# The last layer norm of a decoder step, with the samples left in four row groups

**Profile.** How to read it: one execution, slowest core, us unless ns; L and a number is a source line. 1 busy time by engine, 2 the same in 40 slices (tenths; PEclk the granted TensorE clock), 3 DMA queues, 4 the chain that set the end, 5 groups by cost and what they waited for, 6 DMA issues and landing times.

```text
span 1446.7 us, 33863 instructions
## 1 busy us (share of the span) xinstructions
PE 1227.6 (85%) x13196; PEld 684.5 (47%) x13197; DVE 423.2 (29%) x920; ACT 320.6 (22%) x630; POOL 248.1 (17%) x541
## 2 busy tenths in 40 slices
PE   8997788998895998999988879788797887978873
PEld 6785556786473554444444324343242432424321
DVE  3334443124247322223222212122121221212215
ACT  0024445213216121211212111121111211112114
POOL 2000000000013231222222112121122211222112
PEclk9999899999996999999999899898998999989896
DMA  9416259342887799989899999999999999999994
GB/s 304 146 63 236 88 207 321 117 146 100 274 296 287 308 415 383 392 348 418 363 418 419 418 418 417 418 419 418 417 417 418 419 418 417 417 418 418 419 417 172
DMA packets 117500, 481.73 MB, mean 333 GB/s; under 512 B 8042, under 2 KB 40978, under 8 KB 84466
## 3 DMA queue, kind: packets, MB, share of 16 engines
q1 hardware_dynamic: 115682, 475.50, 82.8%
q0 software_dynamic: 1728, 5.53, 1.1%
q10 hardware_dynamic: 48, 0.13, 0.0%
HBM read 475.49 MB, written 5.64 MB: 333 GB/s over the span
## 4 chain that ended last, share of the span: by engine, by line
PE 36%; DMA 24%; SPq 16%; DVE 5%; issue 4%; ACT 2%; DVEq 0%; POOL 0%; ACTq 0%; POOLq 0%
DMA ring<-in_w_down 14%; PE bank L1068 13%; SPq L1163 11%; PE bank L534 8%; DMA area<-in_w_down 8%; PE bank L1091 6%; SPq L1161 4%; PE bank L524 2%; DVE area L2310 2%; DMA ring<-in_w_gu 2%; ACT area L1421 1%; PE bank L543 1%; PE bank L866 1%; PE bank L697 1%; DMA ring<-in_cache_mem_v 1%
## 5 line engine op out<-in xcount | busy, mean ns | idle before, releaser
L1068 PE MATMUL bank<-ring,area 128*32 128x512 f32 x2192 | 286.7, 654 | 62.4 <-DMA ring<-in_w_gu 62.4
L2321 DVE TENSOR_SCALAR area<-bank 128x256 f32<-128x256 f32 x51 | 21.6, 424 | 715.6 <-PE bank L1068 715.6
L1421 ACT ACTIVATE area<-bank 128x256 f32<-128x256 f32 (+5 forms) x303 | 124.5, 445 | 456.7 <-PE bank L1091 203.3
L1068 PEld LDWEIGHTS bank<-ring,area 128*32 128x32 f32 x2192 | 70.3, 113 | 246.4 <-DMA ring<-in_w_gu 137.1
L1068 PE MATMUL bank<-area 128*32 128x512 f32 x1072 | 140.9, 651 | 31.2 <-DMA area<-in_w_gu 31.2
L534 PE MATMUL bank<-ring 128*128 128x288 f32 x640 | 158.4, 410 | 3.7 <-DMA ring<-in_w_in 1.4
L1091 PE MATMUL bank<-ring,area 128*32 128x256 f32 x2240 | 132.6, 381 | 21.1 <-DMA ring<-in_w_down 14.0
L2310 DVE TENSOR_TENSOR area<-area,bank 128x512 f32<-128x512 f32 (+1 forms) x255 | 143.5, 625 | 5.2 <-PE bank L1007 5.2
L534 PEld LDWEIGHTS bank<-ring 128*128 128x128 f32 x640 | 122.3, 192 | 38.6 <-DVE ring L2042 1.8
L1785 ACT ACTIVATE area<-area 128x256 f32<-128x256 f32 x51 | 21.3, 417 | 466.9 <-DVE area L2321 466.9
L1375 POOL TENSOR_SCALAR area<-consts,area 128x128 f32<-128x128 f32 x156 | 122.6, 796 | 11.1 <-POOL area L1371 11.1
(11 more groups left out here) (235 smaller groups left out, 1119.2 us busy)
## 6 DMA issues: line engine op xcount, KB each, us to landing
ring<-in_w_gu SPq DMA_DIRECT2D x170, 1024.0 KB, 19.0
ring<-in_w_down SPq DMA_DIRECT2D x88, 1024.0 KB, 22.1
area<-in_w_gu SPq DMA_DIRECT2D x86, 1024.0 KB, 19.9
area<-in_w_down SPq DMA_DIRECT2D x40, 1024.0 KB, 22.2
ring<-in_w_in SPq DMA_DIRECT2D x12, 1024.0 KB, 9.8
ring<-in_w_mkv SPq DMA_DIRECT2D x8, 1024.0 KB, 10.8
ring<-in_cache_k SPq DMA_DIRECT2D x16, 512.0 KB, 5.5
ring<-in_cache_v SPq DMA_DIRECT2D x16, 512.0 KB, 6.2
```

The costliest lines, as they stand in the source:

```text
L1068: last = pe.matmul(bank[1][CAP * j:CAP * j + CAP, :], xgT[:, k, :], quarter(w, j), start=False, stop=(k == KB - 1))
L1421: return act.activation(out, in_, ACT.Copy, scale=scale)
```

**Old kernel.**

| what | value |
|---|---|
| median of 3 runs | 1451.13 us (1447.48 to 1451.43) |
| the profiled execution, its own time | 1448.48 us |
| span of its profile | 1446.7 us |
| PE busy | 1227.6 us (85%) |
| DVE busy | 423.2 us (29%) |
| ACT busy | 320.6 us (22%) |
| HBM read | 475.49 MB, 333 GB/s over the span |
| last piece of w_down landed | 1421.25 us |
| ACT table loads after 1422 us | 6, of 1.28 us each |
| store of 512 KB of y_prompt, issue to landing | 2.6 us |

**Computes.**

```python
def layer_norm(x, g, b):
    xf = x.astype(F32)
    xc = xf - jnp.mean(xf, axis=-1, keepdims=True)
    var = jnp.mean(xc * xc, axis=-1, keepdims=True)
    return (xc * lax.rsqrt(var + LN_EPS) * g + b).astype(x.dtype)

...
        tok = jnp.concatenate([xp.reshape(n_tok_p, d), xs.reshape(n_dec * dec_len, d)], axis=0)
        ffn = moe_ffn(tok, w_router[l], b_router[l], w_gu[l], b_gu[l], w_down[l], b_down[l])
        tok = layer_norm(DEEPNORM_ALPHA * tok + ffn, ln3_g[l], ln3_b[l])
        xp = tok[:n_tok_p].reshape(n_seq, seq_len, d)
        xs = tok[n_tok_p:].reshape(n_dec, dec_len, d)
```

**Patch.** The samples stay folded. A product with a constant matrix `group_mean`, which is built before the experts, averages mean and mean square over the four row groups. Their gains and biases are loaded folded as well (`ln3_s`, eight small loads), and four small stores write the samples. The root is a square root on ScalarE of a reciprocal from VectorE. The sample addition is done first instead of last. The first chunk's left half gets gain and bias on GpSimd, its right half on VectorE; the second chunk gets subtraction, scale, gain and bias by two `scalar_tensor_tensor` on VectorE. The diff, without the declarations of two semaphores:

```diff
@@ -229,7 +229,8 @@
 
         tokn = area[:, 0:3072].bitcast(BF16).rearrange("p (s c n) -> p s c n", s=3, c=2)
         toks = area[:, 3072:3584].bitcast(BF16)
-        acc = carve(area, 4608, 3, D)
+        acc = carve(area, 4608, 2, D)
+        group_mean = area[:, 7168:7168 + P]
         acc2 = area[:, 7680:7936]
         xgT = carve(area, 8192, KB, CAP)
         gate_s = carve(area, 8704, 256)
@@ -280,7 +281,7 @@
         router_bias, router_sum = area[:, 15872:15904], area[:, 15904:15936]
         mean_sq = lnv
         mean_s = ring[:, W0 + 11520:W0 + 11520 + T]
-        ln3 = carve(ring, 6 * SLOT, 2, D)
+        ln3, ln3_s = carve(ring, 6 * SLOT, 2, D), carve(ring, 7 * SLOT, 2, 256)
         bgu_f = area[0:96, 19968:19968 + 2048]
         bgu_r = area[0:96, 17024:17024 + 2048]
 
@@ -1020,11 +1023,14 @@
 
             def combine_last(n):
 
+                combine_samples(2)
                 for c in range(2):
                     for j in range(REPS):
+                        if LAST_BANK[c][j] == 2:
+                            pe.wait_ge(added, n * 5 + 2)
                         combine_part(c, j, LAST_BANK[c][j], 0).then_inc(comb, 1)
-                pe.wait_ge(added, n * 5 + 2)
-                combine_samples(LAST_BANK[0][0])
+                pe.wait_ge(fin_part, 1)
+                pe.matmul(bank[3][:, 256:258], group_mean, small[:, 20:22], start=True, stop=True).then_inc(fin_sum, 1)
 
             def gather(n):
 
@@ -1215,14 +1221,20 @@
             slot_free(blocks_before(NE - 2), 6)
             for i, name in enumerate(("ln3_g", "ln3_b")):
                 sp.dma_start(ln3[:, i, :], A[name].broadcast_to([P, D])).then_inc(ln3_in, 16)
-
-
+            slot_free(blocks_before(NE - 2), 7)
+            for i, name in enumerate(("ln3_g", "ln3_b")):
+                for j in range(REPS):
+                    sp.dma_start(ln3_s[NS * j:NS * j + NS, i, :],
+                                 A[name][:, 256 * j:256 * j + 256].broadcast_to([NS, 256])).then_inc(ln3_in, 16)
+
+
+            sp.wait_ge(fin_ready, 2)
+            sp.dma_start(O["y_prompt"][P:NPT, :], acc[:, 1, :]).then_inc(y_stored, 16)
             sp.wait_ge(fin_pool, 2)
-            sp.dma_start(O["y_prompt"][0:P, :], acc[:, 0, :]).then_inc(y_stored, 16)
-            sp.wait_ge(fin_ready, 1)
-            sp.wait_ge(fin_pool, 4)
-            sp.dma_start(O["y_prompt"][P:NPT, :], acc[:, 1, :]).then_inc(y_stored, 16)
-            sp.wait_ge(y_stored, 16 * 3)
+            sp.dma_start(O["y_prompt"][0:P, 0:512], acc[:, 0, 0:512]).then_inc(y_stored, 16)
+            sp.wait_ge(fin_ready, 3)
+            sp.dma_start(O["y_prompt"][0:P, 512:D], acc[:, 0, 512:D]).then_inc(y_stored, 16)
+            sp.wait_ge(y_stored, 16 * (3 + REPS))
 
 
         @block.gpsimd
@@ -1391,15 +1403,11 @@
             expert_block(pool.value_load(order[0:1, NE - 1:NE], min_val=0, max_val=NE - 1), 0)
 
 
-            pool.wait_ge(ln3_in, 32)
+            pool.wait_ge(ln3_in, 16 * (2 + 2 * REPS))
             pool.wait_ge(fin_norm, 1)
-            pool.tensor_tensor(acc[:, 0, :], acc[:, 0, :], ln3[:, 0, :], ALU.mult).then_inc(fin_pool, 1)
+            pool.tensor_tensor(acc[:, 0, 0:512], acc[:, 0, 0:512], ln3[:, 0, 0:512], ALU.mult).then_inc(fin_pool, 1)
             pool.wait_ge(fin_pool, 1)
-            pool.tensor_tensor(acc[:, 0, :], acc[:, 0, :], ln3[:, 1, :], ALU.add).then_inc(fin_pool, 1)
-            pool.wait_ge(fin_norm, 2)
-            pool.tensor_tensor(acc[:, 1, 512:D], acc[:, 1, 512:D], ln3[:, 0, 512:D], ALU.mult).then_inc(fin_pool, 1)
-            pool.wait_ge(fin_pool, 3)
-            pool.tensor_tensor(acc[:, 1, 512:D], acc[:, 1, 512:D], ln3[:, 1, 512:D], ALU.add).then_inc(fin_pool, 1)
+            pool.tensor_tensor(acc[:, 0, 0:512], acc[:, 0, 0:512], ln3[:, 1, 0:512], ALU.add).then_inc(fin_pool, 1)
             pool.wait_ge(keys_stored, 16 * 2)
             pool.wait_ge(values_stored, 16 * 2)
             pool.wait_ge(stored, 16 * 2)
@@ -1419,12 +1427,6 @@
 
             def copy(out, in_, scale=1.0):
                 return act.activation(out, in_, ACT.Copy, scale=scale)
-
-            def load_table(function):
-
-                act.wait_ge(eps_ready, 3)
-                settle()
-                step(act.activation(eps_small[:, 2:3], eps_small[:, 0:1], function))
 
             def carry(name, out, view):
 
@@ -1796,28 +1798,22 @@
                 expert_block()
 
 
-            load_table(ACT.Ln)
-
-            def final_root(c):
-                r = CHUNKS[c][1]
-                act.wait_ge(fin_var, c + 1)
-                var, root = small[0:r, 17 + 2 * c:18 + 2 * c], small[0:r, 24 + c:25 + c]
-                step(act.activation(root, var, ACT.Ln, bias=eps_col(LN_EPS, r)))
-                settle()
-                act.activation(root, root, ACT.Exp, scale=-0.5).then_inc(fin_root, 1)
-
-            def final_norm(c):
-
-                x = acc[0:CHUNKS[c][1], c, :]
-                r = CHUNKS[c][1]
-                act.wait_ge(fin_scale, c + 1)
-                act.activation(x, x, ACT.Identity, bias=small[0:r, 28 + c:29 + c], scale=small[0:r, 24 + c:25 + c]).then_inc(fin_norm, 1)
-
-            for c in range(3):
-                final_root(c)
-                final_norm(c)
-            act.wait_ge(fin_ready, 2)
-            act.dma_start(O["y_sample"], acc[0:NS, 2, :]).then_inc(y_stored, 16)
+            act.preload_act_table_set("sqrt_and_others")
+
+            def final_root(i, c):
+                act.wait_ge(fin_var, i)
+                act.activation(small[:, 24 + c:25 + c], small[:, 24 + c:25 + c], ACT.Sqrt).then_inc(fin_root, 1)
+
+            final_root(1, 0)
+            act.wait_ge(fin_scale, 1)
+            for h in range(2):
+                x = acc[:, 0, 512 * h:512 * h + 512]
+                act.activation(x, x, ACT.Identity, bias=small[:, 28:29], scale=small[:, 24:25]).then_inc(fin_norm, 1)
+            final_root(2, 2)
+            final_root(3, 1)
+            act.wait_ge(fin_ready, 1)
+            for j in range(REPS):
+                act.dma_start(O["y_sample"][:, 256 * j:256 * j + 256], acc2[NS * j:NS * j + NS, :]).then_inc(y_stored, 16)
 
 
         @block.vector
@@ -2298,6 +2294,9 @@
 
             dve.wait_ge(acc_ready, 1)
             dve.sem_inc(added, 1)
+            dve.tensor_scalar(group_mean.rearrange("p (j n) -> p j n", j=REPS), C("eye4").unsqueeze(1).broadcast_to([P, REPS, NS]),
+                              1.0 / REPS, None, ALU.mult).then_inc(moe_dve, 1)
+            dve.wait_ge(moe_dve, 1)
             blocks_done = dve.alloc_register("dve_blocks")
             dve.reg_mov(blocks_done, 0)
 
@@ -2320,10 +2319,10 @@
                 dve.wait_ge(gu_done, n + 1)
                 dve.tensor_scalar(gate_s, bank[1][:, 0:256], LIMIT, None, ALU.min).then_inc(sig_in, 1)
                 dve.tensor_scalar(up_s, bank[1][:, 256:512], LIMIT, -LIMIT, ALU.min, ALU.max).then_inc(moe_dve, 1)
-                dve.wait_ge(moe_dve, n * 2 + 1)
+                dve.wait_ge(moe_dve, n * 2 + 2)
                 dve.wait_ge(sig_in, n + 1)
                 dve.scalar_tensor_tensor(up_s, up_s, 1.0, gate_s, ALU.add, ALU.mult).then_inc(moe_dve, 1)
-                dve.wait_ge(moe_dve, n * 2 + 2)
+                dve.wait_ge(moe_dve, n * 2 + 3)
                 dve.wait_ge(sig_ready, n + 1)
                 dve.tensor_tensor(act_s, up_s, sig_s, ALU.mult).then_inc(act_ready, 1)
                 add_outputs(n)
@@ -2334,53 +2333,73 @@
 
             n = dve.snap(blocks_done)
 
+            def moments(c):
+
+                return small[:, 16 + 2 * c:18 + 2 * c]
+
             def final_add(c):
                 for j in range(REPS):
-                    dve.wait_ge(comb, n * 5 + REPS * c + j + 1)
+                    dve.wait_ge(comb, n * 5 + 1 + REPS * c + j + 1)
                     a = acc[:, c, 256 * j:256 * j + 256]
-                    dve.tensor_tensor(a, a, bank[LAST_BANK[c][j]][:, 0:256], ALU.add).then_inc(added, 1)
+                    step(dve.tensor_tensor(a, a, bank[LAST_BANK[c][j]][:, 0:256], ALU.add))
 
             def final_stats(c):
 
-                r = CHUNKS[c][1]
-                st = (gate_s, sig_s, up_s)[c][0:r, 0:12]
+                st = (gate_s, sig_s)[c][:, 0:12]
+                settle()
                 for h in range(2):
-                    step(dve.bn_stats(st[:, 6 * h:6 * h + 6], acc[0:r, c, 512 * h:512 * h + 512]))
+                    step(dve.bn_stats(st[:, 6 * h:6 * h + 6], acc[:, c, 512 * h:512 * h + 512]))
                 settle()
-                dve.bn_aggr(small[0:r, 16 + 2 * c:18 + 2 * c], st).then_inc(fin_var, 1)
-
-            def final_scale(c):
-
-                r = CHUNKS[c][1]
-                dve.wait_ge(fin_root, c + 1)
-                dve.scalar_tensor_tensor(small[0:r, 28 + c:29 + c], small[0:r, 16 + 2 * c:17 + 2 * c], -1.0,
-                                         small[0:r, 24 + c:25 + c], ALU.mult, ALU.mult).then_inc(fin_scale, 1)
+                step(dve.bn_aggr(moments(c), st))
+
```

(64 more changed lines are left out.)

**After the run.** The kernel needs nearly the same time, 0.38% less.

| | before | after |
|---|---|---|
| median | 1448.74 us (12 runs, 1447.48 to 1451.43) | 1443.36 us (12 runs, 1441.71 to 1447.37) |
| the profiled execution, its own time | 1448.48 us | 1444.18 us |
| span of its profile | 1446.7 us | 1442.4 us |
| last piece of w_down landed | 1421.25 us | 1422.45 us |
| from that landing to the end of the span | 25.45 us | 19.95 us |

The ratio of after to before is 0.9962, with a 95% interval of 0.9953 to 0.9970. The kernel became faster by 0.38%, or 5.4 us of the medians.

A forecast was written before the change was run, and what follows sets the result against it. Weights bound the kernel up to the last expert, then a serial tail led by VectorE; its terms end near 1439.0 and the store by 1441 against 1446.7, about 6 us less: 1445.2 us, between 1441.5 and 1448.8.

The forecast's parts named there:

- The path: Up to the last expert the kernel waits for weights, landing at 1421.25; the change acts only on the serial tail of about 25 us.
- The copies: In the tail, four copies gathering the samples take 5.18 us, two held by GpSimd's products of 2.34 us; all go.
- the samples' full-width work: At the end of the old tail, two additions of 1.21 us for the samples alone; forecast to go.
- The sum on VectorE: VectorE's terms in the tail, added up from 1423.74, end near 1439.0.
- Additions, statistics and final instructions: VectorE's tail: additions 1.41 and 1.4; statistics 2.0 and 1.9; sample apply 0.8, second chunk 2.5, half first chunk 1.4 us.
- the small instructions: On VectorE between second-chunk additions and second statistics: about eight at 0.17 us with their gaps, 1.9 us.
- The wait for GpSimd: At the second inverse, its small tensor_scalar may wait for GpSimd as the copies did, up to 0.8 us.
- The stores: At the end, second-chunk stores lie beside the path; a last 256 KB store lands by 1441, after VectorE ends near 1439.0.
- The way to end slower: Eight small loads in 1 KB rows at the queue's end hold VectorE until after 1436, ending near 1453 us; slower: 0.05.

**Why the prediction was right, and where its steps missed.**

The forecast of 1445.2 us, faster by about 6 us, came out as 1443.36 us, faster by 5.4 us. The time lies 1.8 us under the forecast mainly because the median of before, from which the 6 us were taken, was 1451.13 us in three runs and 1448.74 us in twelve. The range, 1441.5 to 1448.8 us, was wide enough to hold even an unchanged kernel at 1448.74 us, so that the time fell into it says little; the size of the gain says more.

Part of the close hit is luck. From the landing of the last weights to the end the forecast comes to 19.75 us (1441 less 1421.25), and 19.95 were measured. Two misses cancel in it: the work on VectorE was put 1.0 us too long and the end behind it 1.15 us too short. Both follow below.

**The main cause.** The time from the landing of the last weights to the end went from 25.45 to 19.95 us, mainly because two things that hid each other left the end together: four copies that unfold the samples (5.18 us) and, ahead of each root, table loads of ScalarE (1.28 us each). With both taken out of the old kernel this stretch shrinks by 3.87 us, to 21.58, and the kernel's time to 0.9974 of before. Alone, leaving out the copies gives 0.96 us and the square root 1.33 us, counted from VectorE's first addition (0.73 and 0.80 us from the landing, since TensorE's granted clock was lower there in these two executions: 0.87 and 0.76 against 1.00). Neither is to be seen in the times (ratios 0.9999 and 0.9998). What hid the gain was shown by name: without the copies VectorE waits 2.74 us for ScalarE's second root and then 1.55 us for GpSimd; with the square root alone the copies still take 4.73 us beside GpSimd. From the other side, logarithm and exponential put back into the new kernel cost 2.58 us from the first addition (ratio 0.9983), and VectorE's three waits for roots add up to 2.59 us.

**The rest.** Of the 5.50 us, 1.63 are left (21.58 less 19.95). VectorE's work from its first addition to its last instruction is 2.36 us shorter than in the old kernel without copies and with the square root (14.30 for 16.66 us), and the end behind it 0.72 us longer (3.15 for 2.43). Folded samples, fused instructions on the second chunk, GpSimd with 2.52 us of work instead of 7.20, another order and an end with two more large stores all lie in them. GpSimd's part is the likeliest: VectorE's instructions beside it took at least 3.4 us more than alone in the old kernel with both edits and 0.77 in the new one. The difference, 2.6 us, is as much as VectorE's whole gain. But the new one has work that the other lacks, and no run split the 1.63 us, so this is argued, not shown.

**The path.** That the weights bound all up to the last expert, and that the change acts only behind them, held: the last weights took 22.21 us to land before and 22.23 after, and from 1200 us to that landing the transfers ran at 417 GB/s in both. The landing itself came 1.2 us later after the change, within the 3.3 us by which it differs among the eight profiled executions.

**The copies.** The prediction said that two of the four run only as fast as GpSimd's products end, and that they, the table loads and the samples' full-width work would all go. The chain of waits of before, 1421 to 1447 us, bears out the first (start, us, what):

```profile
1430.54 2.13 DVE area L2371
...
1432.70 2.38 DVE area L2371
...
1435.12 0.28 DVE area L2371
...
1435.43 0.28 DVE area L2371
```

Two copies of the same shape took 0.28 us each once GpSimd was done, and the first two ended at 1432.67 and 1435.08, each 0.14 us behind a GpSimd instruction (1432.53 and 1434.94). So about 4 us of the 5.18 us were waiting, which is why the next instruction inherited so much of it when the copies were left out. All three went; one table load is left, at 1424.04 us, where VectorE doesn't wait for it.

**The sum on VectorE.** Forecast were 15.3 us from the first addition to the last instruction. Measured are 14.3 (1424.95 to 1439.25). Additions, statistics and final instructions came within 0.2 us each. The mis-sized term is the small instructions: eight at 1.9 us in the forecast, six in 0.97 us in the trace (1430.84 to 1431.81), since they start only 0.07 to 0.25 us apart, where the forecast had 0.24 for each.

**The wait for GpSimd.** Up to 0.8 us was put down to the small tensor_scalar of the second inverse. The size was right and the instruction wrong. That tensor_scalar took 0.15 us in the new kernel with GpSimd's sum running beside it (1433.36, GpSimd from 1433.34 on), and as much in the old kernel with the square root (1430.13, GpSimd from 1430.04 on). The wait fell on the samples' 128x256 instruction, which has two inputs in SBUF: 1.25 us, and 0.48 us with GpSimd's pair taken out.

**The stores.** The prediction put the stores of the second chunk beside the path and 2 us behind the last instruction. From the last instruction of VectorE to the end are 3.15 us (1439.25 to 1442.4); before, with the samples' small store last, it was 2.45. The transfers of after between 1434 and 1443 us, in 40 slices of 0.225 us, show one unbroken block:

```profile
DMA  0000000000413223140006999998999993000000
GB/s 0 0 0 0 0 0 0 0 0 0 105 41 86 59 55 91 41 105 0 0 0 273 437 382 364 419 437 310 382 391 373 373 410 110 0 0 0 0 0 0
```

All 1024 KB of the prompt go out from about 1438.7 to 1441.6 us, at some 390 GB/s. The last 256 KB, issued at 1439.28, share this block with the 768 KB issued at 1437.95 and 1438.36, and took 2.7 us from issue to landing. Before, each store ran without another beside it: 512 KB took 2.6 us and 128 KB 2.0. From these an estimate for 256 KB alone is 2.2 us, so about 0.5 us of the longer end would come from the stores ahead. No run moved a store, so this share is argued, not shown. How much an earlier store of the first chunk's left half, ready at 1434.60, would give was not tried.

**The way to end slower.** The prediction had the eight new small loads hold VectorE until after 1436, with an end near 1453 us. Nothing waited for them: they were issued from 1411.1 to 1414.7 and took 12.1 to 14.0 us, so all had landed by 1428.7, and the first instruction of VectorE that needs them began at 1433.63, on the heels of the reciprocal ahead of it (1433.54). The sum was wrong too: from 1436 on the forecast's own terms, 0.8 + 2.5 + 1.4 us and 2 us for the store, end at 1442.7, earlier than the 1446.7 of before. To end slower the loads would have had to hold VectorE past 1440.

**What to carry to other kernels.**

A serial tail over several engines seldom returns the busy time of what is cut out of it. Before counting a gain, let the next engine in line run early and look for what it meets: here 5.2 us of copies were worth about 1 us until the roots behind them were made cheap too. When GpSimd and VectorE share the work of a tail, don't count the halves as running side by side: an instruction of VectorE with two inputs in SBUF ended only with the GpSimd instruction beside it (1.71 us for 0.16, and 1.25 for 0.48). Compare lengths from a common event, not spans: the landing of the weights moved by 3 us between executions, as much as most of these edits were worth. Then look at the clock behind that event as well: it moved the first addition by up to 0.5 us more, where a single edit gave 1.0 or 1.3 us.

**What the hardware showed that was not expected.**

- A VectorE instruction over a single column can take 1.71 us. The scalar_tensor_tensor of 128x1 ended with GpSimd's sum in the kernel without copies, and took 0.16 us with GpSimd's work on that chunk left out. Longer beside GpSimd were also a tensor_tensor of 128x512 (1.64 for 0.69 us), the scalar_tensor_tensor of 128x256 (1.25 for 0.48) and the copies inside SBUF (2.13 and 2.38 for 0.28); the pair of statistics, with one input, took 1.27 us beside GpSimd, and the 128x1 tensor_scalar and reciprocal 0.15 and 0.17 us. The Trainium skill, SBUF — State Buffer, section "SBUF: two separate sides", says that VectorE and GpSimd take a shared pair of ports as an exclusive lock for a whole instruction, and that two SBUF inputs or a 2-port mode ask for it. The traces agree for the instructions that took longer: the one-column instruction ended at 1434.51 and GpSimd's sum at 1434.50.
- GpSimd seems to wait too. Its 128x512 instruction takes 1.26 us alone and took 1.66 us at 1438.45 in the old kernel with the square root, where VectorE's 128x512 product ran from 1438.31 to 1438.98. No run took that product away.
- A table load costs 1.28 us from its start to the next activation, no more: in the kernel before, a load starts at 1427.07 and the exponential at 1428.36. The Trainium skill, ScalarE: Activation LUTs, section "What ACT_TABLE_LOAD costs", gives about 2.66 us for a switch, 1283 ns of load and about 1380 ns of drain. The first part is what the trace has. The second doesn't show here: the logarithm ahead of that load ended at 1427.04, and the measurement decides.
